# Sample value columns sent through memory feature by sample, instead of as rows turned on TensorE

## The chip, the core and the metric

The kernel runs on one core of one Trainium2 chip. TensorE (PE) multiplies matrices, VectorE (DVE) and ScalarE (ACT) work elementwise, GpSimd (POOL) does some elementwise work on the side, and SyncE (SP) issues the loads. The metric is the device time of one execution in microseconds, and lower is better.

## What is computed

One layer of a hybrid decoder is applied to 256 prompt tokens and to 8 single-token samples together. For each of 8 heads there is a retention branch (keys of 128 features, values of 256) and an HGRN2 branch (keys of 128, values of 128). Every sample carries its own state for each branch and head, and the part that the change touches is the update of these states and what is read from them:

```
S_ret[b] = gamma_h * S_ret[b] + k[b] v[b]^T        # 128 x 256, for each sample b of 8
S_hg[b]  = diag(f[b]) * S_hg[b] + (1-f[b]) i[b]^T  # 128 x 128
o_ret[b] = S_ret[b]^T q[b];   o_hg[b] = S_hg[b]^T qh[b]
```

Around this stand the input projection, the prompt's chunkwise attention, the two output projections, a gated merge and a SwiGLU block. The outputs are the activations of prompt and samples and all new states.

## The kernel before

Activations lie with features on the 128 partitions and tokens along the free axis: columns 0 to 255 are the prompt, columns 256 to 263 the samples (`NP:T` in the code). Weights are streamed in chunks of 512 KB through a ring of four slots. SP loads a chunk (`raw`), ACT rounds it to `hi` (L503), DVE takes the rest to `lo` (L846), and PE multiplies `hi` and `lo` with the high and low parts of the activations, 24 matmuls for each chunk (L1271 to L1273). There are three stages: the heads (up to some 552 us), the merge and output projections, and the feed-forward block.

A head takes 20 chunks, in five groups of four that fill the PSUM pairs pA and pB in turn. Each engine runs the same list of steps i = 0 to 19, one for each chunk, and the attention of the head is spread between them by hand (`attend(i, h)` on PE, the branches on `i` or `step` on ACT and DVE). In head 0 the steps after 13 come one place later (`stage_of`). The order on each engine is that of the program, and semaphores hold the engines together.

The samples' values take this way. At i = 11 DVE writes the retention values of all tokens to `vT` (L999). At step 13 PE turns the samples' 8 columns of `vT` into rows with two transposes (`row_of`, L1303, called at L1339), ACT copies them to `v_row` (L599) and sends them to memory as eight rows (L602). At step 14 ACT reads the 8 KB back to all 128 partitions as `v_all` (L672), 1 MB in all. At step 15 DVE updates the eight states S_ret with one instruction each (L1078). The HGRN2 values go the same way: `hig` (L1012), one transpose behind the state matmul L1361 (L1363), a DVE copy to `hv_row` (L1071), a write from ACT (L656), a read to `hv_all` at step 16 (L666, 512 KB), and eight updates of S_hg (L1104) at i = 17 (18 in head 0).

At i = 19 DVE scales PE's last group into `rg_gate` (L1015), which also frees pA for the next head (`a_free`), and PE reads all sample outputs from the states (L1407), for which it waits on `ret_updated` and `hg_updated`. ACT copies them out as `o_rows` (L693), and PE turns those in step 0 of the next head (L1312), behind its first chunk.

Of the kernel before, what the change touches and what calls it, by code (L numbers as in the profile page):

```python
# [36 lines left out]
F32 = mybir.dt.float32  # L37
# [4 lines left out]
P = 128  # L42
D = 2048
KT = D // P
NP = 256
NS = 8
T = NP + NS
H = 8
DK = 128
RV = 256  # L50
HV = 128
# [64 lines left out]
def build(nc, consts, vectors, xT, w_in, w_ret, w_hg, w_out, w_fin, w_fout, s_ret, s_hg,  # L116
          yT, ret_p, hg_p, ret_s, hg_s):
    with ExitStack() as ctx:
        def sem(name):
            return ctx.enter_context(nc.semaphore(name))  # L120

        def alloc(stack, name, shape, dt=F32):
            return stack.enter_context(nc.sbuf_tensor(name, shape, dt))
# [27 lines left out]
        heads = ExitStack()  # L151
# [11 lines left out]
        hkey = alloc(heads, "hkey", [P, T])  # L163
# [9 lines left out]
        hval_nat = alloc(heads, "hval_nat", [P, 2, HV])  # L173
        kbar_nat = alloc(heads, "kbar_nat", [P, 2, DK])
        v_nat = alloc(heads, "v_nat", [P, 2, RV])
        v_row = alloc(heads, "v_row", [P, RV])
        hv_row = alloc(heads, "hv_row", [P, HV])
        hv_all = alloc(heads, "hv_all", [P, NS, HV])
        kd_nat = alloc(heads, "kd_nat", [P, 2, DK])


# [16 lines left out]
        kbar, q_carry = rg_sig[:, 0, 0:NP], ret_scores[:, NP:384]  # L198

        spread = ExitStack()  # L200
        v_all = alloc(spread, "v_all", [P, NS, RV])
        spread.close()
        passing = ExitStack()
        hq_sig = alloc(passing, "hq_sig", [P, T])
# [91 lines left out]
        products = sem("products")  # L296
        hkey_turned = sem("hkey_turned")

        v_row_done, v_row_out, v_all_in = sem("v_row_done"), sem("v_row_out"), sem("v_all_in")
        hv_row_out, hv_all_in = sem("hv_row_out"), sem("hv_all_in")  # L300
        ret_scaled, hg_scaled = sem("ret_scaled"), sem("hg_scaled")
        ret_updated, hg_updated = sem("ret_updated"), sem("hg_updated")
# [28 lines left out]
        carried = sem("carried")  # L331


        v_dram = nc.dram_tensor("v_rows", [H, NS, RV], F32, kind="Internal").ap()
        hv_dram = nc.dram_tensor("hv_rows", [H, NS, HV], F32, kind="Internal").ap()

        def rows(w):
            return w.rearrange("(c k p) n -> c p k n", k=CK, p=P)
# [151 lines left out]
        def _(act):  # L490
# [87 lines left out]
            def head(h, first=False):  # L578
# [3 lines left out]
                for i in range(HEAD_CHUNKS):  # L582
# [4 lines left out]
                    if step == 13:  # L587

                        if first:
                            act.wait_ge(cst_in, 48)  # L590
                        act.wait_ge(p7_full, h * N7 + (TK0 + 1))
                        for b in range(2):
                            last = fn(kd_nat[:, b, :], p7[:, 0, b * 128:b * 128 + 128], ACT.Copy,
                                      scale=c_kdec[:, b, bass.ds(h, 1)])
                        last.then_inc(p7_free, 1)
                        act.wait_ge(p56_full, h * N56 + (TV0 + 1))
                        if not first:
                            act.wait_ge(v_row_out, h * 16)
                        copy(v_row[0:NS], p56[0:NS, 1, 0:RV]).then_inc(v_row_done, 1)  # L599
                        copy(v_nat[:], p56[:, 0, :].rearrange("p (b e) -> p b e", b=2)).then_inc(p56_free, 1)  # L600
                        act.wait_ge(v_row_done, h + 1)
                        act.dma_start(v_dram[bass.ds(h, 1)].rearrange("h b e -> (h b) e"), v_row[0:NS]  # L602
                                      ).then_inc(v_row_out, 16)
                    split_hi(4 + i, c + (4 + i), 1, halves_in)
                    if first and i == 0:
                        square(0)
# [16 lines left out]
                    if not first:  # L623
                        tail(i, h)
                        if i == 5:
                            spread_norms(h)
                    if i == (12 if first else 9):
                        if first:
                            act.wait_ge(cst_in, 48)
                        act.wait_ge(state_in_ret, h * 64 + 64)  # L630
                        fn(S_ret[:], S_ret[:], ACT.Copy, scale=cst[:, bass.ds(h + K_GAMMA, 1)]).then_inc(ret_scaled, 1)
                    elif i == (17 if first else 10):
                        act.wait_ge(state_in_hg, h * 64 + 64)
                        for b in range(NS):
                            last = fn(S_hg[:, b, :], S_hg[:, b, :], ACT.Copy, scale=forget[:, NP + b:NP + b + 1])
                        last.then_inc(hg_scaled, 1)
                    if i == 3 and not first:

                        gate_sigmoids(h)
                    elif i == (8 if first else 7):  # L640

                        act.wait_ge(chunk_used, c + (i + 1 + RING))
                        copy(qk_raw[:], pB[:, :, 0:T]).then_inc(qk_copied, 1)
                        copy(qk_swap[0:64], pB[64:128, :, 0:T]).then_inc(qk_copied, 1)
                        copy(qk_swap[64:128], pB[0:64, :, 0:T]).then_inc(b_free, 1)
                    elif step == 15:

                        act.wait_ge(b_free, h * 2 + 3)
                        copy(hval_back[:], hig[:, 0, P:NP][:, ::-1]).then_inc(hval_turned, 1)
                        fn(hg_sig[:], hig[:, 1, :], ACT.Sigmoid).then_inc(hg_sig_done, 1)  # L650

                        act.wait_ge(normed, h * 4 + 4)
                        act.wait_ge(p4_full, h * N4 + (OR1 + 1))
                        copy(oT[:, :, 0:NP], p4[:, 0, :].rearrange("p (e n) -> p e n", e=2)).then_inc(p4_free, 1)
                        act.wait_ge(p7_free, h * N7 + (SF1 + 2))
                        act.dma_start(hv_dram[bass.ds(h, 1)].rearrange("h b e -> (h b) e"), hv_row[0:NS]  # L656
                                      ).then_inc(hv_row_out, 16)
                        act.dma_start(ret_p[bass.ds(h, 1)].rearrange("h d e -> (h d) e"), ret_stage[:]
                                      ).then_inc(prompt_out_ret, 16)
                    elif step == 16:  # L660

                        act.wait_ge(p7_full, h * N7 + (TI2 + 1))
                        copy(hval_nat[:], p7[:, 0, 0:256].rearrange("p (b e) -> p b e", b=2))
                        copy(kbar_nat[:], p7[:, 0, 256:512].rearrange("p (b e) -> p b e", b=2)).then_inc(p7_free, 1)
                        act.wait_ge(hv_row_out, h * 16 + 16)
                        act.dma_start(hv_all[:], hv_dram[bass.ds(h, 1)].broadcast_to([P, NS, HV])).then_inc(hv_all_in, 16)  # L666
                    elif step == 14:

                        act.wait_ge(ret_mid_full, h + 1)
                        copy(S_mid[:], pA[:, 0, 0:RV]).then_inc(ret_mid_done, 1)  # L670
                        act.wait_ge(v_row_out, h * 16 + 16)
                        act.dma_start(v_all[:], v_dram[bass.ds(h, 1)].broadcast_to([P, NS, RV])).then_inc(v_all_in, 16)  # L672
                    elif i == 18:

                        act.wait_ge(hg_mid_full, h + 1)
                        copy(hg_mid[:], pB[:, 0, 0:HV]).then_inc(hg_mid_done, 1)
# [161 lines left out]
        def _(dve):  # L838
# [148 lines left out]
            def head(h, first=False):  # L987
# [3 lines left out]
                for i in range(HEAD_CHUNKS):  # L991
# [74 lines left out]
                    elif step == 15:  # L1066

                        dve.wait_ge(p7_full, h * N7 + (SF1 + 1))
                        if not first:
                            dve.wait_ge(hv_row_out, h * 16)  # L1070
                        nc.vector.tensor_copy(hv_row[0:NS], p7[0:NS, 0, 384:512])  # L1071
                        dve.wait_ge(ret_mid_done, h + 1)
                        dve.wait_ge(prompt_out_ret, h * 16 + 16)
                        tt(ret_stage[:], p7[:, 0, 0:RV], S_mid[:], ALU.add).then_inc(p7_free, 1)
                        dve.wait_ge(v_all_in, h * 16 + 16)
                        dve.wait_ge(ret_scaled, h + 1)
                        for b in range(NS):
                            last = stt(S_ret[:, b, :], v_all[:, b, :], qk[:, 1, NP + b:NP + b + 1], S_ret[:, b, :],  # L1078
                                       ALU.mult, ALU.add)
                        last.then_inc(ret_updated, 1)  # L1080
                    elif step == 16:
# [17 lines left out]
                    if i == (18 if first else 17):  # L1099
# [1 line left out]
                        dve.wait_ge(hv_all_in, h * 16 + 16)  # L1101
                        dve.wait_ge(hg_scaled, h + 1)
                        for b in range(NS):
                            last = stt(S_hg[:, b, :], hv_all[:, b, :], hkey[:, NP + b:NP + b + 1], S_hg[:, b, :],  # L1104
                                       ALU.mult, ALU.add)
                        last.then_inc(hg_updated, 1)
                    elif i == 19:
# [151 lines left out]
        def _(pe):  # L1259
# [38 lines left out]
                    last = transpose(out[:, b * width:b * width + 128], block, c_ident)  # L1298
                return last

            def row_of(out, samples):

                return transpose(out, samples, c_ident)  # L1303

            def tail(i, h):

                if i == 0:
# [16 lines left out]
            def attend(i, h):  # L1324

                if i == 13:
# [9 lines left out]
                    pe.wait_ge(p56_free, h * N56 + (TV0 + 1))  # L1336
                    pe.wait_ge(a_free, h * 3 + 3)
                    for e in range(2):
                        row_of(p56[0:NS, 1, e * 128:e * 128 + 128], vT[:, e, NP:T])  # L1339
                        last = natural(p56[:, 0, e * 128:], vT[:, e, :], 256)  # L1340
                    last.then_inc(p56_full, 1)
                elif i == 14:
# [5 lines left out]
                elif i == 15:  # L1348
# [9 lines left out]
                        last = mm(p4[:, 0, e * 256 + P:e * 256 + NP], S_mid[:, of_e], q_carry, start=False, stop=True)  # L1358
                    last.then_inc(p4_full, 1)
                    pe.wait_ge(p7_free, h * N7 + (SF1 + 1))  # L1360
                    mm(p7[:, 0, 0:RV], kd_nat[:, 1, :], v_nat[:, 1, :], start=True, stop=True)  # L1361
                    pe.wait_ge(b_free, h * 2 + 3)
                    row_of(p7[0:NS, 0, 384:512], hig[:, 0, NP:T]).then_inc(p7_full, 1)  # L1363
                elif i == 16:

                    pe.wait_ge(products, h * steps + steps)
                    pe.wait_ge(p7_free, h * N7 + (TI2 + 1))
                    pe.wait_ge(hkey_turned, h + 1)
                    pe.wait_ge(hval_turned, h + 1)
                    natural(p7[:, 0, 0:256], hig[:, 0, :], 128, second=hval_back[:])  # L1370
                    natural(p7[:, 0, 256:512], kbar, 128).then_inc(p7_full, 1)

# [253 lines left out]
```

## Time and profile before

| | |
|---|---|
| median of three runs | 1744.54 us (1743.85 to 1744.68) |
| profiled execution, its own time | 1744.08 us |
| its span in the trace | 1742.1 us, so 2.0 us lie around it |
| mean granted clock of TensorE | 0.998 of full speed |
| PE busy | 1726.6 us |
| DVE busy | 1064.9 us |
| ACT busy | 799.0 us |
| POOL busy | 247.3 us |

The busy time of an engine is the union of its instructions. Matmuls overlap, so what one matmul costs is read from the distance of two starts, not from its duration. In the rows, a bracket says how long the engine sat idle before an instruction and what ended that.

### The profile page before, as it was taken

The page shows a single profiled execution, that of the slowest core. Times are in us where ns is not written, and L with a number is a line of the kernel's source. Part 1 is how long each engine was busy: PE and PEld are TensorE (multiplying, and loading weights), DVE is VectorE, ACT ScalarE, POOL GpSimd, SP SyncE. Part 2 cuts the span into 40 slices and gives each one's busy share as a digit, 9 for nine tenths or more (in the row PEclk, how much of TensorE's full clock was granted, in tenths as well). Part 3 has the DMA queues.
Part 4 walks back from the last instruction along what each step waited for, and adds up shares of the span by engine and source line. Part 5 has one row for each costly group of instructions (what it writes and reads, how often), then busy time and mean ns, then how long its engine had stood idle before and what let it go on. Part 6 is the DMA issues. An engine that isn't in the chain of part 4 may idle for free.

```text
span 1742.1 us, 37526 instructions
## 1 busy us (share of the span) xinstructions
PE 1726.6 (99%) x14460; PEld 1712.0 (98%) x14460; DVE 1064.9 (61%) x1267; ACT 799.0 (46%) x995; POOL 247.3 (14%) x344
## 2 busy tenths in 40 slices
PE   9999999999999999999999999999999999999997
PEld 9999999999999999999999999999999999999997
DVE  7867766766766755555566655555555555545444
ACT  7465465565564633444434443444444443333332
POOL 0372461551642000000000000000000000000000
PEclk9999999999999999999999999999999999999999
DMA  9867767777677555555566556655555556555553
GB/s 314 257 214 239 228 206 248 224 226 241 208 232 232 177 186 182 182 181 181 181 209 205 180 180 188 183 182 179 182 181 181 180 180 187 184 184 175 189 182 111
DMA packets 393656, 346.78 MB, mean 199 GB/s; under 512 B 13184, under 2 KB 388864, under 8 KB 392576
## 3 DMA queue, kind: packets, MB, share of 16 engines
q1 hardware_dynamic: 371136, 318.71, 59.6%
q10 hardware_dynamic: 22464, 27.27, 4.4%
q8 instruction: 41, 0.67, 0.2%
q14 instruction: 15, 0.12, 0.0%
HBM read 329.51 MB, written 16.42 MB: 199 GB/s over the span
## 4 chain that ended last, share of the span: by engine, by line
PE 95%; DVE 2%; POOL 1%; DMA 1%; issue 0%; SPq 0%; ACT 0%; DVEq 0%; ACTq 0%
PE pA L1271 15%; PE pA L1273 14%; PE pA L1272 14%; PE pB L1271 13%; PE pB L1273 13%; PE pB L1272 13%; PE p L1271 3%; PE p L1273 3%; PE p L1272 3%; DMA raw<-in_w_in 1%; PE p L1381 1%; PE p L1407 1%; PE p L1298 0%; DVE lo L846 0%; PE p L1356 0%
## 5 line engine op out<-in xcount | busy, mean ns | idle before, releaser
L846 DVE TENSOR_TENSOR lo<-raw,hi 128x1024 fp32r<-128x1024 f32 x564 | 701.5, 1247 | 541.9 <-ACT hi L503 535.8
L503 ACT CAST hi<-raw 128x1024 fp32r<-128x1024 f32 x564 | 590.7, 1048 | 700.4 <-PE pA L1273 322.1
L1271 PE MATMUL pA<-h_hi,hi 128*128 128x264 f32 x1680 | 481.0, 286 | 1.4 <-issue 1.1
L1273 PE MATMUL pA<-h_hi,lo 128*128 128x264 f32 x1680 | 475.5, 283 | 0.0
L1272 PE MATMUL pA<-h_lo,hi 128*128 128x264 f32 x1680 | 475.5, 283 | 0.0
L1271 PE MATMUL pB<-h_hi,hi 128*128 128x264 f32 x1464 | 417.4, 285 | 0.2 <-DVE lo L846 0.2
L1273 PE MATMUL pB<-h_hi,lo 128*128 128x264 f32 x1464 | 414.5, 283 | 0.0
L1272 PE MATMUL pB<-h_lo,hi 128*128 128x264 f32 x1464 | 414.4, 283 | 0.0
L1271 PEld LDWEIGHTS pA<-h_hi,hi 128*128 128x128 f32 x1680 | 315.9, 188 | 7.9 <-issue 6.3
L1272 PEld LDWEIGHTS pA<-h_lo,hi 128*128 128x128 f32 x1680 | 316.0, 188 | 0.0
L1273 PEld LDWEIGHTS pA<-h_hi,lo 128*128 128x128 f32 x1680 | 315.8, 188 | 0.0
L1271 PEld LDWEIGHTS pB<-h_hi,hi 128*128 128x128 f32 x1464 | 275.3, 188 | 0.7 <-DVE lo L846 0.4
L1272 PEld LDWEIGHTS pB<-h_lo,hi 128*128 128x128 f32 x1464 | 275.3, 188 | 0.2
L1273 PEld LDWEIGHTS pB<-h_hi,lo 128*128 128x128 f32 x1464 | 275.2, 188 | 0.0
L832 POOL TENSOR_TENSOR x<-x,vec 128x528 f32<-128x528 f32 x8 | 12.2, 1523 | 1185.3 <-DVE sq L1245 1158.0
L1271 PE MATMUL pB<-hid_hi,hi 128*128 128x264 f32 x352 | 99.8, 284 | 0.0
L1271 PE MATMUL pA<-hid_hi,hi 128*128 128x264 f32 x352 | 99.7, 283 | 0.0
L1273 PE MATMUL pB<-hid_hi,lo 128*128 128x264 f32 x352 | 99.6, 283 | 0.0
L1272 PE MATMUL pB<-hid_lo,hi 128*128 128x264 f32 x352 | 99.6, 283 | 0.0
L1272 PE MATMUL pA<-hid_lo,hi 128*128 128x264 f32 x352 | 99.6, 283 | 0.0
L1273 PE MATMUL pA<-hid_hi,lo 128*128 128x264 f32 x352 | 99.5, 283 | 0.0
L1271 PE MATMUL p<-ro_hi,hi 128*128 128x264 f32 x256 | 72.6, 284 | 0.0
(274 smaller groups left out, 2373.2 us busy)
## 6 DMA issues: line engine op xcount, KB each, us to landing
raw<-in_w_fin SPq DMA_DIRECT2D x176, 512.0 KB, 3.5
raw<-in_w_in SPq DMA_DIRECT2D x128, 512.0 KB, 3.7
raw<-in_w_in SPq DMA_DIRECT2D x188, 256.0 KB, 4.2
raw<-in_w_fout SPq DMA_DIRECT2D x88, 512.0 KB, 3.9
raw<-in_w_ret SPq DMA_DIRECT2D x32, 512.0 KB, 4.3
raw<-in_w_out SPq DMA_DIRECT2D x32, 512.0 KB, 4.5
S_ret<-in_s_ret SPq DMA_DIRECT2D x32, 256.0 KB, 3.8
v_all<-v_rows ACTq DMA_DIRECT2D x8, 1024.0 KB, 6.4
```

Source lines behind the costliest of these rows:

```text
L503: copy(hi[s], raw[s]).then_inc(hi_done, 1)
L832: tt(x2[:, 2 * g:2 * g + 2, :], x2[:, 2 * g:2 * g + 2, :], vec[:, V_FINAL + 2 * g:V_FINAL + 2 * g + 2].rearrange("p (k a) -> p k a", a=1). ...
L846: tt(lo[s], raw[s], hi[s].bitcast(F32), ALU.subtract).then_inc(split_done, 1)
L1271: mm(outs[t][:, ::-1], w_hi, a_hi[:, kt, ::-1], start=(kt == 0), stop=False)
L1272: mm(outs[t][:, ::-1], w_hi, a_lo[:, kt, ::-1], start=False, stop=False)
L1273: last = mm(outs[t][:, ::-1], w_lo, a_hi[:, kt, ::-1], start=False, stop=(kt == CK * n - 1))
L1381: last = mm(p56[:, n // 4, (n % 4) * P:(n % 4) * P + P], k_lev[n][:], q_lev[n][:], start=True, stop=True)
L1407: last = mm(p7[32 * g:32 * g + 32, 0, cols], rows[:, 32 * b:32 * b + 32], state[:, b, :], start=(r == 0), stop=(r == 1), tile_position=(0, ...
```

## The change

The samples' columns go to memory as they lie, straight from `vT` and `hig`, with a run of eight floats (32 bytes) for each feature. What is read back is then feature by sample on every partition, and the updates pick every eighth float. The three transposes for each head, `v_row`, `hv_row` and their copies are gone. The write of `vT` stands at i = 11 on ACT, behind a wait for `a_free`; the write of `hig` stands at step 15, ahead of the other work of that step. PE's wait for `hig` moves from step 15 to step 16.

```
-        v_row = alloc(heads, "v_row", [P, RV])
-        hv_row = alloc(heads, "hv_row", [P, HV])
-        hv_all = alloc(heads, "hv_all", [P, NS, HV])
+        hv_all = alloc(heads, "hv_all", [P, HV, NS])
-        v_all = alloc(spread, "v_all", [P, NS, RV])
+        v_all = alloc(spread, "v_all", [P, RV, NS])
-        v_dram = nc.dram_tensor("v_rows", [H, NS, RV], F32, kind="Internal").ap()
-        hv_dram = nc.dram_tensor("hv_rows", [H, NS, HV], F32, kind="Internal").ap()
+        v_dram = nc.dram_tensor("v_rows", [H, 2, P, NS], F32, kind="Internal").ap()
+        hv_dram = nc.dram_tensor("hv_rows", [H, HV, NS], F32, kind="Internal").ap()
...
# ACT, step 13
-                        if not first:
-                            act.wait_ge(v_row_out, h * 16)
-                        copy(v_row[0:NS], p56[0:NS, 1, 0:RV]).then_inc(v_row_done, 1)
                         copy(v_nat[:], p56[:, 0, :].rearrange("p (b e) -> p b e", b=2)).then_inc(p56_free, 1)
-                        act.wait_ge(v_row_done, h + 1)
-                        act.dma_start(v_dram[bass.ds(h, 1)].rearrange("h b e -> (h b) e"), v_row[0:NS]
-                                      ).then_inc(v_row_out, 16)
# ACT, i = 11, behind split_hi
+                    if i == 11:
+                        act.wait_ge(a_free, h * 3 + 3)
+                        act.dma_start(v_dram[bass.ds(h, 1)].rearrange("h a p b -> p (h a) b"), vT[:, :, NP:T]
+                                      ).then_inc(v_row_out, 16)
# ACT, step 15
                         act.wait_ge(b_free, h * 2 + 3)
+                        act.dma_start(hv_dram[bass.ds(h, 1)].rearrange("h p b -> p (h b)"), hig[:, 0, NP:T]
+                                      ).then_inc(hv_row_out, 16)
...
-                        act.dma_start(hv_dram[bass.ds(h, 1)].rearrange("h b e -> (h b) e"), hv_row[0:NS]
-                                      ).then_inc(hv_row_out, 16)
# ACT, steps 16 and 14
-                        act.dma_start(hv_all[:], hv_dram[bass.ds(h, 1)].broadcast_to([P, NS, HV])).then_inc(hv_all_in, 16)
+                        act.dma_start(hv_all[:], hv_dram[bass.ds(h, 1)].broadcast_to([P, HV, NS])).then_inc(hv_all_in, 16)
-                        act.dma_start(v_all[:], v_dram[bass.ds(h, 1)].broadcast_to([P, NS, RV])).then_inc(v_all_in, 16)
+                        act.dma_start(v_all[:], v_dram[bass.ds(h, 1)].rearrange("h a p b -> h (a p) b").broadcast_to([P, RV, NS])).then_inc(v_all_in, 16)
# DVE, step 15 and the update of S_hg
-                        if not first:
-                            dve.wait_ge(hv_row_out, h * 16)
-                        nc.vector.tensor_copy(hv_row[0:NS], p7[0:NS, 0, 384:512])
-                            last = stt(S_ret[:, b, :], v_all[:, b, :], qk[:, 1, NP + b:NP + b + 1], S_ret[:, b, :],
+                            last = stt(S_ret[:, b, :], v_all[:, :, b], qk[:, 1, NP + b:NP + b + 1], S_ret[:, b, :],
-                            last = stt(S_hg[:, b, :], hv_all[:, b, :], hkey[:, NP + b:NP + b + 1], S_hg[:, b, :],
+                            last = stt(S_hg[:, b, :], hv_all[:, :, b], hkey[:, NP + b:NP + b + 1], S_hg[:, b, :],
# PE, attend 13, 15, 16
-                        row_of(p56[0:NS, 1, e * 128:e * 128 + 128], vT[:, e, NP:T])
-                    mm(p7[:, 0, 0:RV], kd_nat[:, 1, :], v_nat[:, 1, :], start=True, stop=True)
-                    pe.wait_ge(b_free, h * 2 + 3)
-                    row_of(p7[0:NS, 0, 384:512], hig[:, 0, NP:T]).then_inc(p7_full, 1)
+                    mm(p7[:, 0, 0:RV], kd_nat[:, 1, :], v_nat[:, 1, :], start=True, stop=True).then_inc(p7_full, 1)
+                    pe.wait_ge(b_free, h * 2 + 3)
```

## Rows read from the trace of the kernel before

**Rows 1.** The page's first part: busy time of each engine.

```profile
PE 1726.6 (99%) x14460; PEld 1712.0 (98%) x14460; DVE 1064.9 (61%) x1267; ACT 799.0 (46%) x995; POOL 247.3 (14%) x344
```

**Rows 2.** All row transposes L1303 on PE: duration ns min/median/max, first and last start.

```profile
L1303 PE MATMUL p<-cst,vT x16: 272/272/273, 52.6 to 526.4; 128*8 128x128 f32 x16
...
L1303 PE MATMUL p<-cst,hig x8: 272/272/273, 62.6 to 534.8; 128*8 128x128 f32 x8
```

**Rows 3.** Timeline of PE in step 13 of head 7: start, duration, us.

```profile
526.11 0.27 PE L1303 MATMUL p<-cst,vT 128*8 128x128 f32 x1
526.22 0.38 PE L1298 MATMUL p<-cst,vT 128*128 128x128 f32 x2
```

**Rows 4.** DVE groups of the state updates: busy us, mean ns of one, idle before.

```profile
L1078 DVE SCALAR_TENSOR_TENSOR S_ret<-v_all,qk,S_ret 128x256 f32<-128x256 f32 x64 | 26.0, 480 | 5.4 <-DMA v_all<-v_rows 5.4
...
L1104 DVE SCALAR_TENSOR_TENSOR S_hg<-hv_all,hkey,S_hg 128x128 f32<-128x128 f32 x64 | 17.5, 346 | 0.0
```

**Rows 5.** Timeline of DVE, second and third of the seven masked copies L1097, head 7.

```profile
542.36 0.45 DVE L1097 COPY_PREDICATED hg_scores<-cst,p 128x128 f32<-128x128 int32 x1
542.88 0.30 DVE L1097 COPY_PREDICATED hg_scores<-cst,p 128x128 f32<-128x128 int32 x1
```

**Rows 6.** Timeline of DVE in steps 11 to 19 of head 7.

```profile
519.88 0.71 DVE L999 TENSOR_TENSOR vT<-pA,rms_inv 128x528 f32<-128x528 f32 x1
...
536.96 3.26 DVE L1078 SCALAR_TENSOR_TENSOR S_ret<-v_all,qk,S_ret 128x256 f32<-128x256 f32 x8 [0.94 <-DMA v_all<-v_rows]
...
545.72 2.19 DVE L1104 SCALAR_TENSOR_TENSOR S_hg<-hv_all,hkey,S_hg 128x128 f32<-128x128 f32 x8
547.82 1.22 DVE L846 TENSOR_TENSOR lo<-raw,hi 128x1024 fp32r<-128x1024 f32 x1
549.30 0.71 DVE L1015 TENSOR_TENSOR rg_gate<-pA,rms_inv 128x528 f32<-128x528 f32 x1 [0.26 <-PE pA L1273]
```

**Rows 7.** Timeline of PE from the end of head 7 into the next stage.

```profile
550.97 0.62 PE L1407 MATMUL p<-S_hg,hq_only 128*32 128x128 f32 x16
551.52 0.39 PE L1271 MATMUL pA<-h_hi,hi 128*128 128x264 f32 x1
...
554.52 0.49 PE L1312 MATMUL p<-cst,o_rows 128*128 128x128 f32 x3
```

**Rows 8.** Timeline of PE in head 0 and the start of head 1.

```profile
57.80 0.36 PE L1271 MATMUL pA<-h_hi,hi 128*128 128x264 f32 x1 [1.08 <-issue]
...
76.69 0.64 PE L1407 MATMUL p<-S_hg,hq_only 128*32 128x128 f32 x16 [0.26 <-DVE S_hg L1104]
77.39 0.39 PE L1271 MATMUL pA<-h_hi,hi 128*128 128x264 f32 x1
...
80.70 0.54 PE L1312 MATMUL p<-cst,o_rows 128*128 128x128 f32 x3 [0.16 <-ACT o_rows L693]
```

**Rows 9.** Timeline of ACT in head 0.

```profile
47.25 1.05 ACT L503 CAST hi<-raw 128x1024 fp32r<-128x1024 f32 x1 [1.14 <-DMA raw<-in_w_in]
...
57.33 0.36 ACT L670 COPY S_mid<-pA 128x256 f32<-128x256 f32 x1
```

**Rows 10.** Timeline of DVE in head 0.

```profile
49.48 0.71 DVE L999 TENSOR_TENSOR vT<-p,rms_inv 128x528 f32<-128x528 f32 x1
...
76.55 0.70 DVE L1015 TENSOR_TENSOR rg_gate<-pA,rms_inv 128x528 f32<-128x528 f32 x1
```

**Rows 11.** Timeline of ACT in head 7: casts and issues of transfers.

```profile
520.31 1.03 ACT L503 CAST hi<-raw 128x1024 fp32r<-128x1024 f32 x1
...
530.42 0.43 ACTq L672 DMA_DIRECT2D v_all<-v_rows  x1
...
539.59 0.36 ACTq L666 DMA_DIRECT2D hv_all<-hv_rows  x1
```

**Rows 12.** Transfers: packets by size, and the loads' queue (share of 16 engines' span).

```profile
DMA packets 393656, 346.78 MB, mean 199 GB/s; under 512 B 13184, under 2 KB 388864, under 8 KB 392576
...
q1 hardware_dynamic: 371136, 318.71, 59.6%
```

More of the change, by code:

```diff
@@ L297, in build @@
         hkey_turned = sem("hkey_turned")
-        v_row_done, v_row_out, v_all_in = sem("v_row_done"), sem("v_row_out"), sem("v_all_in")
+        v_row_out, v_all_in = sem("v_row_out"), sem("v_all_in")
         hv_row_out, hv_all_in = sem("hv_row_out"), sem("hv_all_in")
@@ L1299, in natural @@
                 return last
-            def row_of(out, samples):
-                return transpose(out, samples, c_ident)
             def tail(i, h):
```

## The prediction

> **What bounds the kernel.** I read the page's busy times first, then the waits, then the timelines of head 0 and head 7 on PE, DVE and ACT. The reader is to see that PE is busy for 1726.6 of 1742.1 us [rows 1]: only what takes time from PE, or makes PE wait, changes the result. In the feed-forward and merge stages nothing is changed, so the eight heads decide. In heads 1 to 7 PE runs from one chunk to the next without a gap; head 7 stands for the seven, which repeat it. In head 0 PE does wait: for ACT's S_mid (1.08 us of idle before the matmul at 57.80), for the update of S_hg at 76.69, and for ACT's o_rows at 80.70 [rows 8]. So head 0 is already tied to DVE at its end, and the others have some room. How much room is the number that decides this forecast.
>
> The times are those of the profiled execution: a span of 1742.1 us, 1744.08 us with what lies around it, 0.03% under the median of the runs, 1744.54. A measurement here tells some 0.2% from no change, 3.5 us.
>
> **What the change takes from PE.** 16 transposes of vT and 8 of hig, 272 ns each by duration [rows 2]. They overlap with their neighbours, so the price is the distance of starts: 526.11 to 526.22, 0.11 us [rows 3]. 24 x 0.11 = 2.6 us at most, 0.15%. That is the whole gain on PE, and it is under what the measurement can tell.
>
> In head 0 I count the three at nothing. There PE ends up waiting for DVE's S_hg at 76.69 whatever it saved before [rows 8]. ACT is also held there: its new wait for vT ends when DVE is done with L999, at 49.48 + 0.71 = 50.19 [rows 10], where ACT now starts its next cast at 47.25 [rows 9]. ACT has idle time between there and S_mid at 57.33 [rows 9]; S_mid, for which PE waits at 57.80, comes between 0 and 2.9 us later, and I take a few tenths, which the wait for S_hg swallows. Left: 21 x 0.11 = 2.3 us.
>
> **What costs nothing, and its cover.** In the later heads the wait for vT is over before ACT is there: DVE ends it at 519.88 + 0.71 = 520.59 [rows 6], and ACT's cast ahead of the wait ends at 520.31 + 1.03 = 521.34 [rows 11]. Behind it in ACT's queue stand the casts, which PE needs some chunks later; a late vT would cost ACT alone. The write of vT then has from about 521.3 to the issue of the read at 530.42 [rows 11], 9 us. The read of 1 MB, 128 times the bytes, lands when S_ret starts at 536.96 [rows 6], 6.5 us after its issue. The write of hig goes out in the same step as now, only earlier in it, and its read is still issued at 539.59 [rows 11], six us ahead of the S_hg update at 545.72 [rows 6]. The new packets are 2 x 128 + 128 = 384 for each head. The loads' queue moves a packet in 59.6% x 16 x 1742.1 / 371136 = 45 ns [rows 12]; at that price it is 24 packets on each of 16 engines, 1.1 us for each head, hidden under the ring of four chunks. The dropped ACT and DVE copies free engines that don't bound; in head 7 DVE waits 0.94 us for v_all afterwards in any case [rows 6].
>
> **What the change adds on DVE.** The 16 updates of a head now read one operand at every eighth float. An update of 256 elements takes 480 ns and one of 128 takes 346 [rows 4], so 128 elements stream in 134 ns, some 1.05 ns each. The trace of before has no DVE read with such a step from SBUF. The nearest row is a pattern that is broken on the writing side: the seven masked copies L1097 do the same 128 elements each, in single floats in the first, pairs in the second, runs of four and longer from the third on. The second takes 0.45 us, the third 0.30 [rows 5]: 0.15 us more, one streaming time of 128 elements again. So DVE does pay for a broken pattern, and about double.
>
> Bounds: below, nothing (the masked copies break the output, the updates the input). Above, the price of each touched group of four floats: the pair copy touches 64 such groups in 0.45 less the fixed 0.30 - 0.134 = 0.17, so 0.28 us, 4.4 ns a group; one group for each element makes 4.4 - 1.05 = 3.3 ns more an element. I take the middle one, streaming time doubled, 0.14 us more for 128 elements (between 0.134 and 0.15), since it is what the nearest row shows for the same count of elements. For a head that is 8 x (0.28 + 0.14) = 3.4 us more on DVE, between 0 and 3072 x 3.3 = 10 us.
>
> The Trainium skill bears on this with two pages that point apart. "SBUF — State Buffer", in the section on door 1, says that SBUF is read in lines of 16 bytes, that at least two hits on a line are needed for full bandwidth, and that each new line costs; by it the eighth-float read pays, without a figure. "VectorE: DVE Perf Modes", section "Mode 1× (REGULAR)", says that this mode takes odd strides at one result a cycle; by it the read costs nothing and the first rival below holds. The masked copies, 0.45 us against 0.30, speak against the second as a rule for every pattern.
>
> **Where 3.4 us on DVE go.** DVE's work from S_ret on is nearly unbroken: S_ret at 536.96, then the scores, S_hg at 545.72, lo at 547.82 and rg_gate at 549.30, where the only slack is 0.26 us of waiting for PE [rows 6]. rg_gate ends at 550.01 and frees pA; PE needs that at 551.52 [rows 7]. In head 0 the hand-over is bare: rg_gate ends at 76.55 + 0.70 = 77.25 [rows 10] and PE starts at 77.39 [rows 8], 0.14 us later. The room is therefore 551.52 - 0.14 - 550.01 + 0.26 = 1.6 us for each of heads 1 to 7; the hig transpose, taken away between the issue of the v_all read and this point, makes it 1.5. (For S_hg itself, which ends at 547.91 and is needed at 550.97 [rows 6, 7], it is 3.1, so that wait just stays shut.)
>
> DVE's 3.4 us therefore make PE wait 3.4 - 1.5 = 1.9 us at the start of the next head. What is late next is o_rows: with rg_gate bare ahead of PE, as in head 0, the turn of o_rows comes 80.70 - 77.39 = 3.31 us after PE's start instead of 554.52 - 551.52 = 3.00 [rows 7, 8], 0.3 us more. That makes 2.2 us for each of seven heads, 15.4 us. Head 0 has no room, so all 3.4 us show. The sum: 15.4 + 3.4 - 2.3 = +16.5 us with 0.14; with 0.134 (3.2 us a head) it is 7 x 2.0 + 3.2 - 2.3 = +14.9. I take +15: **1744.08 + 15 = 1759 us, +0.85%**. This case's own range is 1749 to 1766.
>
> **The rivals.**
> *The strided read runs at full rate.* For it: the streaming of one float at a time may not care where the next one lies, and the masked copies break writes, not reads. Then PE keeps its 2.3 us: 1741.8 us, within 0.2%. It decides for every price up to the room: 1.5 us a head, 0.49 ns an element, costs head 0 alone.
> *The price goes by touched groups.* Both broken forms of L1097 touch the same 64 groups, and one price of 4.4 ns would fit them. Then DVE loses 10 us a head: 7 x (10 - 1.5 + 0.3) + 10 - 2.3 = +69 us, 1813 us. Against it: the price is then the full one for each lone float, which nothing here shows for reads.
> *The transfers are the new wait.* The read of v_all might be cut into its 32-byte runs instead of one piece for each partition. Then 128 x 256 = 32768 packets at 45 ns on 16 engines are 92 us for each head, some 700 us in all. Against it: before, the same read was written as 8 runs of 1 KB, and 1080 packets of 8 KB or more were counted [rows 12], which 8 x 128 whole rows explain. Or a write lands later than the room above; at 3 us too late it would cost as much as the strided read.
> *Head 0 gets lighter.* If its waits fall away too (1.08 and 0.26 us [rows 8]) with all 24 transposes, it is 2.6 + 1.3 = 3.9 us, 1740.2, just faster by over 0.2%. Against it: S_mid is then earlier only if ACT is, and ACT is held longer.
>
> **How the numbers follow.** Doubled streaming 0.47; full rate 0.30; price by groups 0.15; transfers 0.04; lighter head 0, or another gain, 0.04. The point is that of the first. The range 1741 to 1766 holds the first two and what lies between them, and leaves out 0.2. Slower than by 0.2%: 0.47 + 0.15 + 0.04 = 0.66; same 0.30; faster 0.04.
>
> **What would show it.** L1078 at some 760 ns and L1104 at some 485 ns after the change (480 and 346 if reads are free, over 1200 if groups are priced); PE idle ahead of the first matmul of heads 1 to 7, released by rg_gate, of about 2 us, and 3 us more ahead of S_hg's L1407 in head 0; no wait of ACT for a value write; no L1303. The forecast is wrong if the updates keep their durations, or if the room of 1.5 us is larger because lo or the scores could start earlier than the chain in head 7 suggests.

## The result and the profile after

The changed kernel takes 1752.97 us (median of six, 1751.73 to 1753.50) against 1744.61 us for the kernel before: a ratio of 1.0047, interval 1.0037 to 1.0057. It is slower by 8.4 us where 15 were forecast. The profiled execution took 1753.46 us, with a span of 1751.5 us; 9.4 us over that of before. In the new file the lines have moved: the updates of S_ret and S_hg are L1071 and L1097, rg_gate is L1011, PE's reading of the states L1394, the chunk matmuls L1264 to L1266, the turn of o_rows L1301, o_rows itself L689, lo L842.

Busy time first, against [rows 1]: PE was busy 1.1 us longer than before, although 24 transposes are gone, and DVE 17.5 us longer.

```profile
PE 1727.7 (99%) x14436; PEld 1712.8 (98%) x14436; DVE 1082.4 (62%) x1259; ACT 797.3 (46%) x987; POOL 246.4 (14%) x344
```

The groups of DVE say where its time went, against [rows 4]: each update of S_ret takes 687 ns instead of 480, each of S_hg 446 instead of 346. That is 64 x (0.207 + 0.100) = 19.6 us, 2.45 us for each head, and the eight dropped hv_row copies give 2.2 us back.

```profile
L1071 DVE SCALAR_TENSOR_TENSOR S_ret<-v_all,qk,S_ret 128x256 f32<-128x256 f32 x64 | 39.0, 687 | 6.3 <-DMA v_all<-v_rows 6.3
...
L1097 DVE SCALAR_TENSOR_TENSOR S_hg<-hv_all,hkey,S_hg 128x128 f32<-128x128 f32 x64 | 23.7, 446 | 0.0
```

Only some of that reaches PE. Its waits (engine, line, what it waited for: us in total, times, longest) name the three places of the forecast: rg_gate and o_rows seven times each, S_hg once, in head 0. A fourth was not forecast: in head 0 PE also waits once for hg_scores, which DVE does behind S_ret.

```profile
PE pA L1264 <- DVE rg_gate L1011: 4.8, 7, 1.0
PE p L1301 <- ACT o_rows L689: 2.0, 7, 0.3
PE p L1394 <- DVE S_hg L1097: 1.7, 1, 1.7
...
PE pB L1381 <- DVE hg_scores L1090: 0.7, 1, 0.7
```

Head 7 on DVE's timeline, against [rows 6]: S_ret takes 4.87 us instead of 3.26, S_hg 2.98 instead of 2.19, and rg_gate now follows lo without the pause in which DVE waited for PE.

```profile
545.16 4.87 DVE L1071 SCALAR_TENSOR_TENSOR S_ret<-v_all,qk,S_ret 128x256 f32<-128x256 f32 x8 [0.89 <-DMA v_all<-v_rows]
...
555.54 2.98 DVE L1097 SCALAR_TENSOR_TENSOR S_hg<-hv_all,hkey,S_hg 128x128 f32<-128x128 f32 x8
558.44 1.21 DVE L842 TENSOR_TENSOR lo<-raw,hi 128x1024 fp32r<-128x1024 f32 x1
559.57 0.70 DVE L1011 TENSOR_TENSOR rg_gate<-pA,rms_inv 128x528 f32<-128x528 f32 x1
```

And the same place on PE's timeline, against [rows 7]. From the S_hg matmuls to the next chunk it was 551.52 - 550.97 = 0.55 us; now it is 560.32 - 559.06 = 1.26. From there to the turn of o_rows it was 3.00 us, now 3.44.

```profile
559.06 0.62 PE L1394 MATMUL p<-S_hg,hq_only 128*32 128x128 f32 x16
560.32 0.39 PE L1264 MATMUL pA<-h_hi,hi 128*128 128x264 f32 x1 [0.64 <-DVE rg_gate L1011]
...
563.76 0.55 PE L1301 MATMUL p<-cst,o_rows 128*128 128x128 f32 x3 [0.29 <-ACT o_rows L689]
```

In head 0, against [rows 8], the matmuls of S_hg start at 79.44 instead of 76.69.

```profile
79.44 0.65 PE L1394 MATMUL p<-S_hg,hq_only 128*32 128x128 f32 x16 [1.71 <-DVE S_hg L1097]
80.13 0.38 PE L1264 MATMUL pA<-h_hi,hi 128*128 128x264 f32 x1
...
83.44 0.54 PE L1301 MATMUL p<-cst,o_rows 128*128 128x128 f32 x3
```

At the turn of o_rows behind head 0 PE is 2.7 us later than before (83.44 against 80.70), behind head 7 it is 9.2 us later (563.76 against 554.52). So head 0 lost 2.7 us and the other seven 6.5 us, 0.93 us each. After the heads little is added: the spans differ by 9.4 us.

### The profile page after: what moved, and what is told of

It is laid out like the page before. It is cut to its first block, busy times and chain, and to the rows that moved or that the text cites. A ratio compares the mean times of both kernels' runs of the same rounds, so it can differ in the third digit from the quotient of the medians.

```text
span 1751.5 us, 37455 instructions
## 1 busy us (share of the span) xinstructions
PE 1727.7 (99%) x14436; PEld 1712.8 (98%) x14436; DVE 1082.4 (62%) x1259; ACT 797.3 (46%) x987; POOL 246.4 (14%) x344
## 2 busy tenths in 40 slices
DMA packets 396728, 346.78 MB, mean 198 GB/s; under 512 B 16384, under 2 KB 391936, under 8 KB 395648
## 4 chain that ended last, share of the span: by engine, by line
PE 84%; DVE 8%; DMA 4%; issue 2%; ACT 1%; SPq 1%; DVEq 0%; ACTq 0%
PE pA L1264 13%; PE pB L1264 13%; PE pB L1266 13%; PE pA L1266 13%; PE pB L1265 13%; PE pA L1265 13%; PE p L1264 3%; PE p L1266 3%; PE p L1265 3%; DMA v_all<-v_rows 3%; DVE S_ret L1071 2%; DVE lo L842 1%; DVE S_hg L1097 1%; DMA raw<-in_w_in 1%; DVE hg_scores L1090 1%
## 5 line engine op out<-in xcount | busy, mean ns | idle before, releaser
L842 DVE TENSOR_TENSOR lo<-raw,hi 128x1024 fp32r<-128x1024 f32 x564 | 703.9, 1251 | 533.9 <-ACT hi L501 527.7
L1264 PE MATMUL pA<-h_hi,hi 128*128 128x264 f32 x1680 | 481.6, 287 | 6.2 <-DVE rg_gate L1011 4.8
L1266 PE MATMUL pA<-h_hi,lo 128*128 128x264 f32 x1680 | 475.6, 283 | 0.0
L1264 PE MATMUL pB<-h_hi,hi 128*128 128x264 f32 x1464 | 417.3, 285 | 0.0
L1266 PE MATMUL pB<-h_hi,lo 128*128 128x264 f32 x1464 | 414.5, 283 | 0.0
L1264 PEld LDWEIGHTS pA<-h_hi,hi 128*128 128x128 f32 x1680 | 315.9, 188 | 12.1 <-issue 5.6
L1266 PEld LDWEIGHTS pA<-h_hi,lo 128*128 128x128 f32 x1680 | 315.8, 188 | 0.0
L1264 PEld LDWEIGHTS pB<-h_hi,hi 128*128 128x128 f32 x1464 | 275.3, 188 | 0.2
L1266 PEld LDWEIGHTS pB<-h_hi,lo 128*128 128x128 f32 x1464 | 275.2, 188 | 0.0
L1264 PE MATMUL pB<-hid_hi,hi 128*128 128x264 f32 x352 | 99.8, 284 | 0.0
L1264 PE MATMUL pA<-hid_hi,hi 128*128 128x264 f32 x352 | 99.7, 283 | 0.0
L1266 PE MATMUL pB<-hid_hi,lo 128*128 128x264 f32 x352 | 99.6, 283 | 0.0
L1266 PE MATMUL pA<-hid_hi,lo 128*128 128x264 f32 x352 | 99.5, 283 | 0.0
L1264 PE MATMUL p<-ro_hi,hi 128*128 128x264 f32 x256 | 72.6, 284 | 0.0
```

The costliest lines, as they stand in the source:

```text
L842: tt(lo[s], raw[s], hi[s].bitcast(F32), ALU.subtract).then_inc(split_done, 1)
L1264: mm(outs[t][:, ::-1], w_hi, a_hi[:, kt, ::-1], start=(kt == 0), stop=False)
L1266: last = mm(outs[t][:, ::-1], w_lo, a_hi[:, kt, ::-1], start=False, stop=(kt == CK * n - 1))
```

## The experiments

Three theories were open. Theory 1: the step of the reads makes DVE slower, and PE pays what exceeds the room of 1.5 to 1.7 us in heads 1 to 7 and everything in head 0. Theory 2: the new transfers, or ACT's wait for vT, cost the time. Theory 3: PE pays for each microsecond on DVE.

**The change without the step.**

```
-  stt(S_ret[:, b, :], v_all[:, :, b], ...)
+  stt(S_ret[:, b, :], v_all[:].rearrange("p e b -> p (e b)")[:, b * RV:b * RV + RV], ...)
-  stt(S_hg[:, b, :], hv_all[:, :, b], ...)
+  stt(S_hg[:, b, :], hv_all[:].rearrange("p e b -> p (e b)")[:, b * HV:b * HV + HV], ...)
```

> The changed kernel, but each update reads consecutive floats of v_all and hv_all instead of every eighth one (the values read are then not the sample's own). The transfers, the missing transposes and ACT's new waits stay. Theory 1 (the step of the reads costs 2.4 us of DVE for a head, and PE pays for it): L1071 and L1097 back to 480 and 346 ns, no wait for rg_gate, 1742 to 1743 us. Theory 2 (the new transfers or ACT's hold cost the time): still some 1753 us.

1742.01 us against 1744.68, a ratio of 0.9986 (0.9976 to 0.9995). The updates are back at 478 and 344 ns, and PE's list of waits has none for rg_gate or o_rows.

```profile
L1071 DVE SCALAR_TENSOR_TENSOR S_ret<-v_all,qk,S_ret 128x256 f32<-128x256 f32 x64 | 26.0, 478 | 4.9 <-DMA v_all<-v_rows 4.9
...
L1097 DVE SCALAR_TENSOR_TENSOR S_hg<-hv_all,hkey,S_hg 128x128 f32<-128x128 f32 x64 | 17.5, 344 | 0.0
```

At the turns of o_rows PE is 0.04 us earlier than before behind head 0 and then 0.32 us earlier with each head, 2.29 us behind head 7. The 32-byte pieces, ACT's wait and the missing transposes together thus gain time; the loss comes with the step. Theory 2 falls.

**The step without the change.** The kernel before, whose updates read every eighth float.

```
-  stt(S_ret[:, b, :], v_all[:, b, :], ...)
+  stt(S_ret[:, b, :], v_all[:].rearrange("p b e -> p (b e)").rearrange("p (e b) -> p e b", b=NS)[:, :, b], ...)
```

> The kernel before, with one edit: the updates read every eighth float of what lies there (the values are then not the sample's own). Transposes, row copies and transfers as before. Theory 1: 686 and 445 ns an update, 2.4 us in head 0 and 2.4 - 1.6 + 0.3 = 1.1 us in each of seven heads, 10 us in all, 1755 us. Theory 2: 1744.6 us.

1753.60 us, a ratio of 1.0051 (1.0034 to 1.0067): nearly the same loss, 8.9 us, with the transposes and row transfers of before, where 10 was expected. The updates take 686 and 444 ns. PE's waits stand at the places of the changed kernel, but those for rg_gate are shorter:

```profile
PE pA L1271 <- DVE rg_gate L1015: 2.6, 7, 0.6
PE p L1312 <- ACT o_rows L693: 2.2, 8, 0.3
PE p L1407 <- DVE S_hg L1104: 1.7, 1, 1.7
```

With the transposes, PE waits 2.6 us for rg_gate, without them 4.8. The difference of 2.2 us is what their absence takes from PE in seven heads (7 x 0.32). Those heads lose 6.5 us in both kernels, so in the changed kernel PE spends its gain on a longer wait for rg_gate. That it must come out so evenly isn't shown: S_ret starts when v_all lands, and that took 6.5 us in the changed kernel and 6.2 here (medians).

**The same work in another order.** In heads 1 to 7 of the changed kernel DVE does lo of the chunks 22 and 23 behind hg_stage, not ahead of and behind rg_gate.

```
-                    split_lo(4 + i, c + (4 + i), 1)
+                    if first or i < 18:
+                        split_lo(4 + i, c + (4 + i), 1)
...
                         stt(hg_stage[:], hg_mid[:], run_f[:, NP - 1:NP], pB[:, 1, 0:HV], ALU.mult, ALU.add
                             ).then_inc(hg_end_done, 1)
+                        if not first:
+                            split_lo(22, c + 22, 2)
```

> The changed kernel, with DVE's lo of the chunks 22 and 23 of heads 1 to 7 moved behind hg_stage, so that rg_gate follows S_hg directly. DVE does the same work. Theory 1 with its room: rg_gate comes 1.1 us earlier, the waits for rg_gate (4.8 us) and o_rows (2.0 us) vanish, head 0 still pays, 1745 to 1747 us. Theory 3 (each microsecond of DVE costs PE, in whatever order): 1753 us. If the late lo of chunk 22 stops PE instead, over 1753.

1744.75 us, a ratio of 1.0002 (0.9992 to 1.0011): 8.2 us are back, with the updates as slow as in the changed kernel (690 and 447 ns). Head 7 on DVE's timeline:

```profile
546.66 2.98 DVE L1098 SCALAR_TENSOR_TENSOR S_hg<-hv_all,hkey,S_hg 128x128 f32<-128x128 f32 x8
549.54 0.71 DVE L1011 TENSOR_TENSOR rg_gate<-pA,rms_inv 128x528 f32<-128x528 f32 x1
...
551.92 2.35 DVE L842 TENSOR_TENSOR lo<-raw,hi 128x1024 fp32r<-128x1024 f32 x2
```

And PE's:

```profile
550.60 0.62 PE L1397 MATMUL p<-S_hg,hq_only 128*32 128x128 f32 x16
551.15 0.39 PE L1267 MATMUL pA<-h_hi,hi 128*128 128x264 f32 x1
```

rg_gate ends at 550.25 and PE goes on at 551.15, 0.55 us behind the start of the S_hg matmuls, as in the kernel before. Each of heads 1 to 7 is again 0.32 us shorter than before; what remains is head 0, 1.9 us longer in the profiled execution, with its 1.7 us wait for S_hg (0.3 before), which this edit leaves. Theory 3 falls: in heads 1 to 7 DVE's time costs only where it stands ahead of rg_gate.

**One of the two reads with a step.**

```
e6: S_ret reads consecutive floats, S_hg every eighth
e7: S_ret every eighth, S_hg consecutive floats
```

> The changed kernel with the stepped read in S_hg alone (S_ret reads consecutive floats, which are not the sample's own): 0.8 us of DVE a head. Theory 1, with room for 1.5 to 1.7 us: heads 1 to 7 don't pay, head 0 pays 0.8 us, 1742.8 us. Theory 3 (PE pays in proportion, 0.8/2.4 of the 11 us between the consecutive and the stepped version): 1745.6 us.

> The changed kernel with the stepped read in S_ret alone (S_hg reads consecutive floats, which are not the sample's own): 1.65 us of DVE a head, about the room. Theory 1: no wait for rg_gate or one under 0.2 us, o_rows late by 0.2 to 0.3 us in each head, head 0 pays 1.65 us, 1744.5 to 1746 us. Theory 3: 1749.5 us.

With S_hg alone (448 ns, 0.8 us a head) it is 1742.75 us, a ratio of 0.9989 (0.9980 to 0.9999). Heads 1 to 7 are 0.32 us shorter than before, each: the 0.8 us vanish in the room, as Theory 1 says; Theory 3 wanted 1745.6. With S_ret alone (686 ns, 1.65 us a head) it is 1745.39 us, a ratio of 1.0004 (0.9995 to 1.0013). There the room is just used up: in the profiled execution, at 1746.80 us the slowest of the ten, rg_gate stops PE once, for 0.3 us, and o_rows five times.

```profile
PE p L1301 <- ACT o_rows L689: 1.2, 5, 0.3
...
PE pA L1264 <- DVE rg_gate L1011: 0.3, 1, 0.3
```

**What a step costs.** One execution, for durations alone: in the changed kernel the eight updates of a head read v_all with different steps.

```
+  S_ret: v_all[:, 0:RV * s:s] with s = (1, 1, 2, 2, 4, 4, 8, 8)[b]
+  S_hg:  v_all[:, 0:HV * s:s] with s = (1, 2, 3, 4, 5, 8, 12, 16)[b]
```

> The changed kernel as a table of prices: the eight updates of S_ret read v_all with a step of 1, 1, 2, 2, 4, 4, 8, 8 floats, those of S_hg with a step of 1, 2, 3, 4, 5, 8, 12, 16 floats of v_all (the values are not the samples' own). If the price goes by lines of four floats, steps 1 and 2 cost 480 and 346 ns, 3 is in between, and 4, 5, 8, 12, 16 cost the same, 686 and 445 ns. If any broken pattern pays, 2 costs as much as 8. If the price grows with the span, 16 costs more than 8.

The timeline of DVE in head 7, the updates of S_hg with steps of 1, 2, 3, 4, 8 and 16 floats (start, duration in us):

```profile
547.69 0.35 DVE L1097 SCALAR_TENSOR_TENSOR S_hg<-v_all,hkey,S_hg 128x128 f32<-128x128 f32 x1
547.96 0.35 DVE L1097 SCALAR_TENSOR_TENSOR S_hg<-v_all,hkey,S_hg 128x128 f32<-128x128 f32 x1
548.22 0.40 DVE L1097 SCALAR_TENSOR_TENSOR S_hg<-v_all,hkey,S_hg 128x128 f32<-128x128 f32 x1
548.53 0.46 DVE L1097 SCALAR_TENSOR_TENSOR S_hg<-v_all,hkey,S_hg 128x128 f32<-128x128 f32 x1
...
549.25 0.45 DVE L1097 SCALAR_TENSOR_TENSOR S_hg<-v_all,hkey,S_hg 128x128 f32<-128x128 f32 x1
...
549.96 0.44 DVE L1097 SCALAR_TENSOR_TENSOR S_hg<-v_all,hkey,S_hg 128x128 f32<-128x128 f32 x1
```

A step of 2 is free, a step of 3 costs half, and from 4 on the price is about the same (0.43 to 0.45 us, medians of the eight heads): 0.1 us for 128 elements, 0.8 ns an element. So not every broken pattern pays, and the price doesn't grow with the span. The Trainium skill's "SBUF — State Buffer" (section on door 1), with its lines of 16 bytes and two hits wanted on each, has this shape. The figure of 0.8 ns comes from this case. The sentence in the Trainium skill's "VectorE: DVE Perf Modes" (section "Mode 1× (REGULAR) — the baseline") on odd strides at one result a cycle, read as a statement on speed, doesn't hold from a step of three floats on: 0.40 us against 0.35 there, 687 ns against 480 at a step of eight.

**Rows turned on DVE.** To keep the gain without the step, DVE turns the last 32 columns of vT and hig in 32x32 blocks, and four transfers each write the samples' rows in pieces of 128 bytes. The reads are row by row, as before the change.

```
+                        for e in range(2):
+                            last = nc.vector.transpose(v_turn[:, e, :], vT[:, e, T - 32:T])
+                        nc.vector.transpose(hv_turn[:], hig[:, 0, T - 32:T]).then_inc(hv_turned, 1)
...
+                        for q in range(4):
+                            act.dma_start(v_dram[bass.ds(h, 1), :, :].rearrange("h b (e q i) -> q (h b) e i", q=4, i=32)[q],
+                                          v_turn[32 * q + 24:32 * q + 32, :, :]).then_inc(v_row_out, 16)
```

> The changed kernel, but the samples' columns are turned into rows on DVE (two 32x32-block transposes of vT, one of hig), written as 64 + 32 pieces of 128 bytes by four transfers each, and read back row by row as before, so that the updates read consecutive floats. The result is the reference's. Theory 1: the gain of the missing transposes stays, 1742 to 1743 us. Rival: eight transfers issued on ACT, 0.3 to 0.4 us each, hold ACT and PE waits for its copies: 1746 us or more.

1743.84 us, a ratio of 0.9995 (0.9986 to 1.0005), between the two expectations. Heads 1 to 7 gain 0.28 us each, but head 0 loses 1.1 us: there the four issues hold ACT for 3.54 us, and PE then idles 0.3 us ahead of the matmul that takes v_nat (L1353) and 1.5 us (1.1 before) where it needs S_mid's copy (L1282). ACT's timeline in head 0:

```profile
52.05 3.54 ACTq L625 DMA_DIRECT2D v_rows<-v_turn  x4
55.69 0.63 ACT L594 ACTIVATE kd_nat<-p,cst 128x128 f32<-128x128 f32 x2 [4.08 <-issue]
```

And from PE's list of waits:

```profile
PE pA L1282 <- issue: 1.5, 1, 1.5
...
PE pA L1353 <- issue: 0.3, 1, 0.3
```

**A version that beats both.** The last kernel, with the order of lo from above in all heads, head 0's rows written by SP, and head 0's copy of S_mid ahead of ACT's cast.

```
+                sp.wait_ge(v_turned, 1)
+                for q in range(4):
+                    sp.dma_start(v_dram[0:1, :, :]..., v_turn[32 * q + 24:32 * q + 32, :, :]).then_inc(v_row_out, 16)
...
+                    if first and step == 14:
+                        act.wait_ge(ret_mid_full, h + 1)
+                        copy(S_mid[:], pA[:, 0, 0:RV]).then_inc(ret_mid_done, 1)
                     split_hi(4 + i, c + (4 + i), 1, halves_in)
```

> The version with rows turned on DVE and consecutive reads, and three edits more: the order of lo behind hg_stage in all heads, head 0's value rows written from SP instead of ACT, and head 0's copy of S_mid ahead of ACT's cast. The result is the reference's. Expected: 7 x 0.32 us from the transposes; in head 0 the waits for S_mid (1.1 us) and S_hg and rg_gate (0.6 us) shrink, 3 to 4 us under the kernel before, 1740.7 to 1741.7 us. If head 0 is held by DVE all the same, 1742.3 us.

1741.87 us against 1744.48, a ratio of 0.9985 (0.9976 to 0.9994): faster than the kernel before by 2.6 us and than the changed one by 11, though not the 3 to 4 us that were expected. Heads 1 to 7 gain 0.28 us each, as in the last version, and the 1.1 us of head 0 are back, but no more: the wait for S_mid has shrunk from 1.1 to 0.5 us and that for S_hg is gone, but PE now waits for ret_stage. What each of the three edits gives by itself wasn't run.

```profile
PE p L1319 <- DVE ret_stage L1094: 1.5, 1, 1.5
...
PE pA L1292 <- issue: 0.5, 1, 0.5
```

## Why the prediction was right, and where it was off

*What PE is relieved of.* 0.11 us for a transpose, three for a head, nothing in head 0: 2.3 us. The version without the step shows 0.32 us for each of seven heads and 0.04 in head 0. This term was right to the tenth. But what PE saves also shortens the room: where PE waits for rg_gate, it makes that wait longer. The forecast counted the gain in full and took only 0.1 us off the room, for the hig transpose.

*What costs nothing.* Right in its sum, as the same version shows. The 8 KB write of vT lands 4.3 us after its issue (median), ahead of its read. That of hig (4 KB) takes 4.9 us, and in all eight heads its read goes out 0.1 us or less behind the landing. So ACT's queue does wait for this write, against the sign "no wait of ACT for a value write"; it costs nothing, since S_hg starts without waiting for hv_all. In head 7:

```profile
542.26 0.36 ACTq L645 DMA_DIRECT2D hv_rows<-hig  x1
...
546.69 0.37 ACTq L662 DMA_DIRECT2D hv_all<-hv_rows  x1
```

The cut read falls as a rival:

```profile
DMA packets 396728, 346.78 MB, mean 198 GB/s; under 512 B 16384, under 2 KB 391936, under 8 KB 395648
```

Those of 8 KB and more are 396728 - 395648 = 1080, as many as before [rows 12], and all packets rose by 3072, where a cut read wanted 32768 for each head. Those under 512 B rose by 3200, 128 more than the 8 x 384 new pieces; the old rows, 16 for each head, are gone.

*The price of a stepped read.* This is the term that was mis-sized. The forecast took the masked copies [rows 5] as the nearest row, 0.14 us more for 128 elements, and so 3.4 us a head; it is 0.10 us and 2.45 us. The masked copies break what is written, in pairs, and they pay where a read with a step of 2 pays nothing: they were a row of another kind, and that their price came within 40% is luck. The rival of the full rate falls (687 ns instead of 480), and so does the price by touched groups, which wanted over 1200 ns.

*The room.* 1.5 us was forecast. In the changed kernel the distance from the S_hg matmuls to the next chunk grew from 0.55 us by 1.0, 0.9, 0.6, 1.0, 0.8, 0.2 and 0.7 us in heads 1 to 7, 0.76 on average, so the room was 2.45 - 0.76 = 1.7 us. In the version with the step alone the distance grew by 0.44 on average, which makes the room 2.0: the transposes, which keep PE 0.32 us longer, are room for DVE. The version with S_ret alone, at 1.65 us, stands right at that edge, the one with S_hg alone well inside.

*o_rows.* 0.3 us a head was forecast; the profile after has 2.0 us in seven waits, and 3.44 - 3.00 = 0.44 us by the distance of starts in head 7.

*Head 0.* Nearly all of DVE's time shows there, as said: from DVE's write of vT to the turn of o_rows it is 83.44 - 49.97 = 33.47 us, where it was 80.70 - 49.48 = 31.22 [rows 8, 10], 2.25 us more.

```profile
49.97 0.71 DVE L995 TENSOR_TENSOR vT<-p,rms_inv 128x528 f32<-128x528 f32 x1
```

The other 0.5 of the 2.7 us lie ahead of vT, in work that the change doesn't touch, and differ from one execution to the next: in the version with another order, whose head 0 is the same, vT came at 49.10, and again it was 33.47 us to the turn. The hold on ACT costs nothing here: the version without the step has it too, and takes 31.09 us. Not all of the 3 us stood ahead of S_hg, as the forecast had it: PE's wait there grew from 0.26 to 1.71 us, and 0.7 came earlier, at hg_scores.

With the measured price, the forecast's own sum is 7 x (2.45 - 1.5 + 0.3) + 2.4 - 2.3 = +8.9 us. The medians show +8.4, the profiled executions +9.4. That it comes so near is in part luck: the room was 0.2 us short and o_rows 0.14 us, and in seven heads the two nearly cancel. The prediction gives two ranges, 1749 to 1766 and 1741 to 1766, and 1752.97 lies in both. The mechanism, the places and the sign held; one price was 40% too high, and since the room is subtracted from it, the sum came out at almost double.

## What to carry to other kernels

A layout that saves another engine 0.3 us may cost DVE 2.4 us in how it reads one operand, and whether that matters depends on what stands behind it: look for the instruction that frees the next stage's buffer (rg_gate here), and subtract the room ahead of it before a cost on a side engine is counted. Where the cost can't be avoided, move work that has time (lo of chunks that PE uses much later) behind that instruction; here the order alone gave back 8.2 us. A cost that lies near the edge of the room should be given a wide range, since an error of 40% in the price became a factor of almost two in the sum. And what an engine saves ahead of such a wait shortens the room by as much: count it in both places or in neither.

## What the runs showed of the hardware that was not expected

In these updates, a DVE read of floats with a step of 2 costs nothing (0.35 us for 128 elements, as with a step of 1), one with a step of 3 takes 0.40, and those with the steps tried from 4 to 16 some 0.43 to 0.45. In the changed kernel a store of 4 to 8 KB in 32-byte pieces takes 4.3 to 4.9 us from issue to landing (medians), longer than the read of 512 KB to all partitions, 3.8 us. A transfer of eight partitions with two runs of 128 bytes each holds ACT's queue for 0.7 us (median) and up to 1.3 us in head 0, against 0.3 us with one such run for each partition and 0.36 us for the issue of the prompt's state of 128 KB.
